# Gate stage of a hybrid encoder layer: rotating temporary tiles, and the weight sums moved from GpSimd to VectorE

**Profiler page.** How to read it: one execution, slowest core, us unless ns; L and a number is a source line. 1 busy time by engine, 2 the same in 40 slices (tenths; PEclk the granted TensorE clock), 3 DMA queues, 4 the chain that set the end, 5 groups by cost and what they waited for, 6 DMA issues and landing times.

```text
span 1091.9 us, 19557 instructions; the slowest of 8 cores (1087.9 to 1091.9 us)
## 1 busy us (share of the span) xinstructions
PE 1037.3 (95%) x5502; PEld 503.1 (46%) x5502; DVE 741.5 (68%) x1254; ACT 561.3 (51%) x1028; POOL 323.4 (30%) x407
## 2 busy tenths in 40 slices
PE   3899999999998989999999999999999999999998
PEld 2345456666544434444444444444444444444443
DVE  3577866666666666666666476676767777777776
ACT  3588889999697323333333345434344444444430
POOL 0000154450330387667583200432131404040000
PEclk9899999999999989999999999999999999999999
DMA  8685643553393313031211483204041322222007
GB/s 269 206 223 194 180 78 72 101 102 74 64 231 72 56 20 58 2 59 21 45 34 59 138 194 74 39 2 77 4 76 18 61 39 39 40 39 40 1 20 289
DMA packets 30630, 93.01 MB, mean 85 GB/s; under 512 B 2880, under 2 KB 15296, under 8 KB 24768
## 3 DMA queue, kind: packets, MB, share of 16 engines
q0 software_dynamic: 9376, 40.90, 21.5%
q1 hardware_dynamic: 21152, 50.86, 14.7%
HBM read 117.96 MB, written 12.58 MB: 120 GB/s over the span
## 4 chain that ended last, share of the span: by engine, by line
PE 82%; ACT 6%; issue 5%; DVE 4%; POOL 2%; DMA 1%; ACTq 0%; SPq 0%; DVEq 0%; POOLq 0%
PE ps L1116 20%; PE ps L1045 15%; PE ps L958 10%; PE ps L1009 5%; PE ps L1036 5%; PE ps L772 4%; PE ps L1064 3%; PE ps L738 2%; PE ps L797 2%; PE ps L1006 2%; PE ps L967 2%; PE ps L733 2%; POOL arena L609 2%; PE ps L810 1%; ACT arena L1245 1%
## 5 line engine op out<-in xcount | busy, mean ns | idle before, releaser
L1116 PE MATMUL ps<-arena 128*128 128x512 bf16 x1024 | 223.5, 379 | 0.0
L1702 DVE TENSOR_TENSOR arena<-ps,arena 128x512 f32<-128x512 f32 x256 | 173.2, 689 | 44.4 <-DVE arena L1702 27.0
L1045 PE MATMUL ps<-arena 128*128 128x512 bf16 x784 | 171.5, 379 | 0.0
L1116 PEld LDWEIGHTS ps<-arena 128*128 128x128 bf16 x1024 | 100.2, 98 | 120.8
L958 PE MATMUL ps<-arena 128*128 128x512 bf16 x588 | 134.4, 382 | 11.7 <-DVE arena L1604 8.5
L1045 PEld LDWEIGHTS ps<-arena 128*128 128x128 bf16 x784 | 76.7, 98 | 92.5
L1359 ACT ACTIVATE arena<-ps 128x512 f32<-128x512 f32 x28 | 16.7, 597 | 168.0 <-PE ps L1045 168.0
L609 POOL TENSOR_TENSOR arena<-arena 128x512 f32<-128x512 f32 (+1 forms) x64 | 83.1, 1328 | 67.3 <-DVE arena L1624 67.3
L958 PEld LDWEIGHTS ps<-arena 128*128 128x128 bf16 x588 | 56.8, 98 | 85.5 <-issue 20.3
L1624 DVE TENSOR_TENSOR arena<-arena,ps 128x512 f32<-128x512 f32 x96 | 65.7, 686 | 24.1 <-PE ps L1009 15.8
L1377 ACT ACTIVATE arena<-arena 128x512 bf16<-128x512 f32 x112 | 70.7, 631 | 10.6 <-ACT arena L1372 0.4
(11 more groups left out here) (169 smaller groups left out, 1619.1 us busy)
## 6 DMA issues: line engine op xcount, KB each, us to landing
arena<-xT SPq DMA_DIRECT2D x20, 1024.0 KB, 10.4
arena<-w_ff POOLq DMA_DIRECT2D x16, 1024.0 KB, 9.1
y<-arena SPq DMA_DIRECT2D x15, 512.0 KB, 3.0
arena<-w_qkv SPq DMA_DIRECT2D x6, 1024.0 KB, 14.8
arena<-w_gate POOLq DMA_DIRECT2D x12, 512.0 KB, 5.9
arena<-nabias_e POOLq DMA_DIRECT2D x4, 1024.0 KB, 9.8
xscratch<-arena SPq DMA_DIRECT2D x64, 64.0 KB, 2.3
arena<-xscratch SPq DMA_DIRECT2D x2, 2048.0 KB, 30.0
```

What stands on the lines that cost most here:

```text
L1045: ins = e.matmul(bank_of(P, j)[:], lhsT=lhsT[:, k, (P % 2) * 128:(P % 2) * 128 + 128], rhs=rhs[:, k, :], start=(start and k == 0), stop=(k ...
L1116: ins = e.matmul(second_bank(i)[:], lhsT=w2s[c % 2][:, fc, d * 128:(d + 1) * 128], rhs=aTb[n % 2][:, fc, (i // 8) * 512:(i // 8) * 512 + 512],
L1702: e.tensor_tensor(out=x1[tb][:, d, :], in0=second_bank(i)[:], in1=x1[tb][:, d, :], op=ALU.add).then_inc(v_f2, 1)
```

**Starting point.**

| | before |
|---|---|
| time, median of 3 | 1093.18 us (1093.13 to 1093.51) |
| profiled execution: time, span of its slowest core | 1093.7 us, 1091.9 us |
| PE busy / DVE busy / ACT busy / POOL busy | 1037.3 / 741.5 / 561.3 / 323.4 us |
| chain that ended last, by engine | PE 82%, ACT 6%, issue 5%, DVE 4%, POOL 2% |
| 450 to 500 us (inside the gate stage): PE / DVE / POOL busy | 47.76 / 33.42 / 31.93 us of 50 |

**Computes.**

```python
def reference(x, mem, ...):                     # x: (4, 4096, 1024) float32
    ...
    h = rmsnorm(x, norm1_g)
    z = h @ w_in
    ...
    gates = jax.nn.sigmoid(z[..., o0:] + b_gate).reshape(B, S, N_BRANCHES, D_MODEL)
    ...
    y_na = neighbourhood_attention_2d(qa, ka, va, na_rpb) @ w_na_o
    y_f = fourier_mix(f_u) @ w_f
    ...
    y_mem = memory_cross_attention(qm, km, vm) @ w_mem_o
    merged = gates[:, :, 0] * y_na + gates[:, :, 1] * y_f + gates[:, :, 2] * y_mem
    x = x + merged @ w_out
    h2 = rmsnorm(x, norm2_g)
    x = x + jnp.square(jax.nn.relu(h2 @ w_ff1)) @ w_ff2
    return x
```

**Patch.**

- A gate tile is no longer tied to a place: `gate_tile(G, j)` rotates the four tiles of a set from use to use, and `tile_added(G, j)` says how many additions must be done before the tile may be written again. W of a group needs only the first addition of the group before; T needs the fourth.
- The five weight sums move from GpSimd to VectorE (`v_gw` replaces `g_gw`). VectorE makes them behind the multiplications of a group: behind G = 0, 1, 2 for `dcp` 0, and for each later `dcp` behind the groups with `p` = 1, `pos` = 1 and 2 and behind that with `p` = 0, `pos` = 0.
- GpSimd keeps the additions of branches and the requests for weights, in an order of its own.
- `sum_h(0)` moves from behind G = 1 to behind G = 0, `differ_h(0)` from behind G = 2 to behind G = 3.

```diff
--- before.py
+++ after.py
@@ -299,9 +299,17 @@
             w = gw[pos]
             return w[:, 0:4, 0:128], w[:, 4:8, 0:128], w[:, 0:4, 128:256], w[:, 4:8, 128:256]
 
-        def gate_set(pos):
-
-            return set_x if pos == 0 else set_y
+        def gate_tile(G, j):
+
+            n, pos = G // 3, G % 3
+            if pos == 0:
+                return set_x[(j + n) % 4]
+            return set_y[(j + 2 * n + pos - 1) % 4]
+
+        def tile_added(G, j):
+
+            n, before = G // 3, (j + 1) % 4
+            return 8 * n + before + 1 if G % 3 == 2 else 8 * n - 3 + before
 
         mT = upper
 
@@ -390,7 +398,7 @@
         d_wf, d_cwf, p_wf, v_wf = sem("d_wf"), sem("d_cwf"), sem("p_wf"), sem("v_wf")
         d_wg, d_wo, d_wout = [sem("d_wg%d" % i) for i in range(3)], [sem("d_wo%d" % i) for i in range(2)], sem("d_wout")
         d_xr0b = sem("d_xr0b")
-        a_gs, v_gs, v_th, g_gw, g_ad = sem("a_gs"), sem("v_gs"), sem("v_th"), sem("g_gw"), sem("g_ad")
+        a_gs, v_gs, v_th, v_gw, g_ad = sem("a_gs"), sem("v_gs"), sem("v_th"), sem("v_gw"), sem("g_ad")
         p_g, p_y, a_g, v_m = sem("p_g"), sem("p_y"), sem("a_g"), sem("v_m")
         d_xr = [sem("d_xr%d" % i) for i in range(4)]
         p_x1, v_x1 = sem("p_x1"), sem("v_x1")
@@ -585,40 +593,37 @@
                 square(i)
             e.wait_ge(p_wf, 8)
             e.dma_start(out=wout, in_=wview(w_out)).then_inc(d_wout, 16)
-            def sum_gate_weights(dcp, pos):
-                a11, a12, a21, a22 = gate_weights(pos)
-                sa, s5, s2 = gate_sums[pos]
-                e.wait_ge(d_wg[pos], 16 * (dcp + 1))
-                if dcp == 0:
-                    e.wait_ge(p_g, gate_products(pos + 1))
-                e.tensor_tensor(out=sa, in0=a11, in1=a22, op=ALU.add).then_inc(g_gw, 1)
-                e.tensor_tensor(out=s5, in0=a11, in1=a12, op=ALU.add).then_inc(g_gw, 1)
-                e.tensor_tensor(out=a12, in0=a12, in1=a22, op=ALU.subtract).then_inc(g_gw, 1)
-                e.tensor_tensor(out=s2, in0=a21, in1=a22, op=ALU.add).then_inc(g_gw, 1)
-                e.tensor_tensor(out=a21, in0=a21, in1=a11, op=ALU.subtract).then_inc(g_gw, 1)
-
-            for G, (dcp, p, pos) in enumerate(GROUPS):
-                n = G // 3
+            def load_gate(dcp, pos):
+                e.wait_ge(p_g, gate_products(6 * (dcp - 1) + 3 + pos + 1))
+                e.dma_start(out=gw[pos], in_=wg_d[dcp, pos].rearrange("p (k c) -> p k c", k=8)).then_inc(d_wg[pos], 16)
+
+            def load_branch(dcp, pos):
+                e.wait_ge(p_y, 4 * (6 * (dcp - 1) + 3 + pos + 1))
+                e.dma_start(out=wo[pos], in_=wo_d[dcp, pos].rearrange("p (k c) -> p k c", k=4)).then_inc(d_wo[pos], 16)
+
+            def add_branches(G):
+                dcp, p, pos = GROUPS[G]
                 for j, (half, tk) in enumerate(PLACES):
-                    if pos > 0:
-                        dc, tb = 2 * dcp + half, 2 * p + tk
-                        e.wait_ge(v_m, 4 * G + j + 1)
-                        if pos == 2:
-                            e.wait_ge(g_ad, 8 * n + j + 1)
-                        out = set_x[j] if pos == 1 else mT[:, dc, tb * 512:(tb + 1) * 512]
-                        e.tensor_tensor(out=out, in0=set_x[j], in1=set_y[j], op=ALU.add).then_inc(g_ad, 1)
-                if n == 0:
-                    sum_gate_weights(0, pos)
-                if p == 1 and dcp < 3:
-                    e.wait_ge(p_g, gate_products(G + 1))
-                    e.dma_start(out=gw[pos], in_=wg_d[dcp + 1, pos].rearrange("p (k c) -> p k c", k=8)).then_inc(d_wg[pos], 16)
-                    if pos < 2:
-                        e.wait_ge(p_y, 4 * G + 4)
-                        e.dma_start(out=wo[pos], in_=wo_d[dcp + 1, pos].rearrange("p (k c) -> p k c", k=4)).then_inc(d_wo[pos], 16)
-                    if pos > 0:
-                        sum_gate_weights(dcp + 1, pos - 1)
-                if p == 0 and dcp > 0 and pos == 0:
-                    sum_gate_weights(dcp, 2)
+                    dc, tb = 2 * dcp + half, 2 * p + tk
+                    e.wait_ge(v_m, 4 * G + j + 1)
+                    if pos == 2:
+                        e.wait_ge(g_ad, 8 * (G // 3) + j + 1)
+                    x, y = gate_tile(G - pos, j), gate_tile(G, j)
+                    e.tensor_tensor(out=x if pos == 1 else mT[:, dc, tb * 512:(tb + 1) * 512], in0=x, in1=y, op=ALU.add).then_inc(g_ad, 1)
+
+            for dcp in range(4):
+                first = 6 * dcp
+                add_branches(first + 1)
+                add_branches(first + 2)
+                if dcp < 3:
+                    load_gate(dcp + 1, 0)
+                    load_branch(dcp + 1, 0)
+                    load_gate(dcp + 1, 1)
+                add_branches(first + 4)
+                if dcp < 3:
+                    load_branch(dcp + 1, 1)
+                    load_gate(dcp + 1, 2)
+                add_branches(first + 5)
 
             def sum_weights(c):
                 a11, a12, a21, a22 = first_weights(c)
@@ -979,18 +984,18 @@
                     gate_bank_free(G, 1)
                     gate_product(1, a22, d2, True)
                     gate_bank_free(G, 2)
-                    e.wait_ge(g_gw, sums + 1)
+                    e.wait_ge(v_gw, sums + 1)
                     gate_product(2, wsa, tsa, True)
                     e.wait_ge(a_gs, snaps)
-                    e.wait_ge(g_gw, sums + 2)
+                    e.wait_ge(v_gw, sums + 2)
                     gate_product(0, ws5, b22, False)
                     e.wait_ge(v_gs, made + S_V)
-                    e.wait_ge(g_gw, sums + 4)
+                    e.wait_ge(v_gw, sums + 4)
                     gate_product(1, ws2, b11, False)
                     e.wait_ge(v_gs, made + S_W)
                     gate_product(2, d7, ts3, False)
                     gate_bank_free(G, 3)
-                    e.wait_ge(g_gw, sums + 5)
+                    e.wait_ge(v_gw, sums + 5)
                     gate_product(3, d6, ts2, True)
                 if pos < 2:
                     e.wait_ge(d_wo[pos], 16 * (dcp + 1))
@@ -1306,10 +1311,9 @@
 
             def gate_sigmoid(G, j):
                 dcp, p, pos = GROUPS[G]
-                n = G // 3
                 half = PLACES[j][0]
                 bcol = V_BG + BR[pos] * 8 + 2 * dcp + half
-                tile = gate_set(pos)[j]
+                tile = gate_tile(G, j)
                 src = tile if G >= 3 and j >= 2 else gate_bank(j)[:]
                 if G < 3:
                     e.wait_ge(p_g, gate_products(G) + j + 1)
@@ -1317,10 +1321,9 @@
                     e.wait_ge(p_g, gate_products(G) + (M5, M2)[j])
                 else:
                     e.wait_ge(v_gs, 6 * (G - 3) + (S_11, S_22)[j - 2])
-                if pos == 2:
-                    e.wait_ge(g_ad, 8 * n + j + 1)
-                elif n > 0:
-                    e.wait_ge(g_ad, 8 * (n - 1) + 4 + j + 1)
+                if G >= 2:
+                    if tile_added(G, j) > 0:
+                        e.wait_ge(g_ad, tile_added(G, j))
                 e.activation(out=tile, in_=src, func=AF.Sigmoid, bias=vec[:, bcol:bcol + 1]).then_inc(a_g, 1)
 
             for G in range(24):
@@ -1589,20 +1592,30 @@
                 e.tensor_tensor(out=b12, in0=b12, in1=b22, op=ALU.subtract).then_inc(v_th, 1)
                 e.tensor_tensor(out=b21, in0=b21, in1=b11, op=ALU.subtract).then_inc(v_th, 1)
 
+            def sum_gate_weights(dcp, pos):
+                a11, a12, a21, a22 = gate_weights(pos)
+                sa, s5, s2 = gate_sums[pos]
+                e.wait_ge(d_wg[pos], 16 * (dcp + 1))
+                if dcp == 0:
+                    e.wait_ge(p_g, gate_products(pos + 1))
+                todo = ((sa, a11, a22, ALU.add), (s5, a11, a12, ALU.add), (a12, a12, a22, ALU.subtract), (s2, a21, a22, ALU.add), (a21, a21, a11, ALU.subtract))
+                for out, x, y, op in todo:
+                    e.tensor_tensor(out=out, in0=x, in1=y, op=op).then_inc(v_gw, 1)
+
             def combine_gates(G):
                 a, b, c, d = [gate_bank(j)[:] for j in range(4)]
-                pos, n = G % 3, G // 3
-                T, W = gate_set(pos)[2:4]
+                T, W = gate_tile(G, 2), gate_tile(G, 3)
                 V = snap
                 sums, prod = 6 * (G - 3), gate_products(G)
                 e.wait_ge(a_gs, G - 2)
                 e.wait_ge(p_g, prod + M4)
                 e.tensor_tensor(out=V, in0=b, in1=V, op=ALU.add).then_inc(v_gs, 1)
-                e.wait_ge(g_ad, 8 * n + 4 if pos == 2 else 8 * n)
+                e.wait_ge(g_ad, tile_added(G, 3))
                 e.wait_ge(v_gs, sums + S_V)
                 e.wait_ge(p_g, prod + M1)
                 e.tensor_tensor(out=W, in0=c, in1=V, op=ALU.add).then_inc(v_gs, 1)
                 e.wait_ge(a_g, 4 * G + 1)
+                e.wait_ge(g_ad, tile_added(G, 2))
                 e.tensor_tensor(out=T, in0=V, in1=a, op=ALU.subtract).then_inc(v_gs, 1)
```

(13 more changed lines are left out.)

**Effect.** Slower: a run takes 0.9% more time than it did.

The changed kernel is slower: it took 1102.7 to 1103.8 us against 1093.1 to 1093.5 us, a ratio of 1.009 (95% interval 1.0067 to 1.0113), about 10 us. (Some runs, of the kernel before too, showed one die at a much lower clock and are left out.) The profiled execution took 1102.73 us, with a span of 1100.9 us on its slowest core.

What follows compares the result with a forecast made beforehand. TensorE was taken to bound the gate stage. New stops for V (13.8 us) plus 0.6 us behind `differ_h(0)` less 10.2 us gave plus 4.2 us, of which 3.6 was taken: 1096.8 us, range 1089 to 1101.

Steps and rivals of the forecast that it cites:

- the clock behind the new stops: Gate stage: the sum priced new stops for V as idle time, with no term for a lower clock behind them.
- V's lateness: Gate stage: six stops of about 2.3 us for V behind `pos` 1 and 2, plus 13.8 us; `differ_h(0)` adds about 0.6.
- The wait for V at G = 3: Gate stage, G = 3: TensorE's stop for V stays, as its sums meet additions too.
- the gain: Gate stage: four waits for W (8.5 us) and slower matmuls behind the longest (1.7 us) go, minus 10.2 us.
- the sign: Whole kernel: slower, plus 4.2 us of which 3.6 was taken; chances: slower 0.60, same 0.18, faster 0.22.
- The way it could have ended on the other side: Gate stage: short sums slip between additions without waiting a turn; some 10 us go, to 1083 us; chance of faster 0.22.

**Why the direction came out as forecast, in part by luck, and the size did not.**

The forecast was 1096.8 us, 3.6 us slower, and 1101 us at most; the kernel became about 10 us slower.

**The main cause.** The weight sums on VectorE stand ahead of V, six times beside two of GpSimd's additions, and TensorE stops 15.3 us for V in the gate stage, where it stopped 2.1 us for V before; behind these stops it runs for a while at half clock, which cost a further 11.5 us on the slowest core. With the stops filled by extra matmuls, so that V came as late but TensorE never idled for long, the kernel took 1093.5 us instead of 1102.8. With the sums moved behind W, so that V came in time, it took 1076.7 us. With the rotating tiles alone and the sums left on GpSimd it took 1081.0 us. On the slowest cores of the profiled executions the gate products took 224.5 us against 212.4 before: 13.2 us more of stops for V and 11.5 us of lower clock, less some 12.8 us that the rotation took away. The kernel as a whole lost less, 9 us there, mostly because the slowest core of before entered these products 2.6 us later.

**The step that failed: the clock behind the new stops.** The sum priced each new stop for V by its idle time and put the clock behind it at nothing, without a reason, though it counted 1.7 us for half-clock matmuls behind a stop of 2.8 us. The trace of the kernel before could be read both ways. Behind its three stops of 1.9 us at G = 6, 12 and 18 eight matmuls took 1.89 us on every core, at full clock. But behind the stop of 2.13 us for V at G = 3 four matmuls took 1.86 to 1.87 us on cores 1, 3 and 5, where they took 1.02 us on the other five. On core 1 the granted clock was 0.51 there:

```profile
395.38 1.86 PE L958 MATMUL ps<-arena 128*128 128x512 bf16 x4 [2.13 <-DVE arena L1600]
```

In the changed kernel the six stops of 2.05 to 2.13 us were followed by a lower clock every time on cores 0, 1 and 4, four times on core 2, and once on cores 3, 5, 6 and 7; on core 0 twelve matmuls took 4.44 instead of 2.75 us, 1.7 us each time. Behind the stop of 2.4 us at G = 3 the clock fell on six of the eight cores. The slowest core sets the time, so it is the unluckiest core that must be priced: the products of the stage took 224.5 us on core 0, 216.3 us on the four cores with the fewest drops, and 213.0 us on every core with the stops filled.

**What held: V's lateness.** The prediction said that short bf16 sums and GpSimd's additions take turns, instruction by instruction, so that five sums take 1.55 us alone and two additions more beside GpSimd; that gave six stops of 2.3 us and one of 0.6 us behind `differ_h(0)`. Measured: 1.76 us alone, 3.9 to 4.0 us beside additions, six stops of 2.05 to 2.13 us and one of 0.47 us. A sum that was held up for a whole turn took 1.07 us more, not the 1.23 us of a whole addition; the long bf16 sums of before, 2.28 against 1.21 us, show the same 1.07 us. The groups whose sums met no addition had no stop, as forecast. The wait for V at G = 3 stayed as well, at 2.4 us against 2.1. The Trainium skill (GPSIMD Engine Reference, "Key points") says that the two engines share their interfaces to SBUF and get in each other's way when VectorE reads two SBUF inputs. The traces agree: the sums as scalar_tensor_tensor, a form slower by itself, were held up by the same 2.2 us, while VectorE's multiplications, which read one input from PSUM, kept their 0.69 us beside the same additions.

**What was sized too low: the gain.** The waits for W were put at 8.5 us, and 1.7 us for the clock behind the longest. The rotation alone brought 12.7 us by the medians (1093.7 to 1081.0). The difference stood in the timeline of before in small pieces that no list of waits named. In ten groups, the seven with `pos` 2 from G = 5 on and three with `pos` 0 (G = 9, 15 and 21), the 28 matmuls took 6.46 to 6.49 us instead of 6.21, as W came just too late there too:

```profile
448.44 6.46 PE L958 MATMUL ps<-arena 128*128 128x512 bf16 x28
```

Ten such pieces make 2.6 us; with the rotation alone every group from G = 4 on took 6.21 us.

**What was luck: the sign.** Without the lower clock, as in the run with the stops filled, the kernel ends at the time of before (1093.5 against 1093.7 us), not 3.6 us above it: the new stops and the gain, at the sizes that they had, come out even. The loss came about only through the lower clock behind the new stops, which the sum left out.

**The way it could have ended on the other side,** that short sums slip between the additions without waiting a turn, did not happen: beside the additions two sums of five took about 1.49 us instead of 0.42.

What stays open is why the clock fell on one core and not on another behind the same stop.

**What to carry to other kernels.**

An engine with spare time on the average can still be late: look at what stands in its program order directly ahead of the operation that the bottleneck waits for, and place new work behind that operation. In this kernel the same sums, put two operations later, turned a loss of 10 us into a gain of 17 us, of which the rotating tiles alone gave 12.7. And price a stop of TensorE as its idle time plus what it may run at half clock behind it, on the core that fares worst.

**What was not expected of the hardware.**

- Stops of nearly equal length had different ends. In the kernel before, 24 stops of 1.9 us (at G = 6, 12 and 18 on each of eight cores) had no lower clock behind them, and one of 2.13 us had it on three cores of eight; in the changed kernel stops of 2.05 us sometimes did. With the slower sums a stop of 3.4 us was followed on all eight cores by twelve matmuls at full clock (2.75 us) at G = 11, and one of 3.45 us by twelve in 5.28 us at G = 12. The length of a stop alone does not tell what follows it.
- A VectorE sum with both inputs in SBUF that met an addition of GpSimd took up to 1.07 us more, whether it took 0.42, 0.68 or 1.21 us by itself.
- Extra, useless matmuls made the kernel faster: 63 of them on each core took away about 9 us.
